# The scatter of the neighbouring expert unit moved amid and behind the w1 and w3 products in all units

### What does this kernel compute?

```python
w = softmax(top_v) * g_w                          # the two experts of a token
combine = sum(one_hot(expert_id, 16) * w[..., None], axis=1)
for e in range(16):
    he = silu(xt @ exp_w1[e]) * (xt @ exp_w3[e])
    out = out + combine[:, e:e + 1] * (he @ exp_w2[e])
x = x + g2 * out
```

### What was edited?

In the static units the scatter of unit k-1 now stands where the loop's units have it: on PE four pieces after the first half of the w1/w3 products, behind a wait for `ye` of unit k-1, and two pieces right behind the second half. On DVE the first two pieces are scaled and added ahead of the product that makes `hid`, in all units (the loop's and the last had three there), and the other four behind the sum of the slot weights.

```diff
 def unit(k, i, last=False):                       # DVE
-    early = i is not None or last
-    if early:
-        add_scattered(k - 1, 0, 3)
+    if i is not None or last or k > 0:
+        add_scattered(k - 1, 0, 2)
     dve.wait_ge(sil_ready, k + 1)
     tt(hid, hid, banks[0][T:2 * T, :], ALU.mult).then_inc(hid_ready, 1)
...
-        if k > 0:
-            add_scattered(k - 1, 0, 2)
     dve.wait_ge(swt_ready, k + 1)
...
-    if early:
-        add_scattered(k - 1, 3, 6)
-    elif k > 0:
+    if i is not None or last or k > 0:
         add_scattered(k - 1, 2, 6)
...
                                                   # PE, in unit()
-        if f == 3 and early:
+        if f == 3 and before is not None:
             pe.wait_ge(ye_ready, 2 * k)
             scatter(k - 1, before, 0, 4)
-        if f == 7 and early:
+        if f == 7 and before is not None:
             scatter(k - 1, before, 4, 6)
-    if before is not None and not early:
-        pe.wait_ge(ye_ready, 2 * k)
     pe.wait_ge(twice_ready, k + 1)
...
     mm.then_inc(map_turned, 1)
-    if before is not None and not early:
-        scatter(k - 1, before, 0, 4)
...
     mm.then_inc(h_turned, 1)
-    if before is not None and not early:
-        scatter(k - 1, before, 4, 6)
     pe.wait_ge(heT_ready, k + 1)
```

### Where does the old version spend its time?

One profiled execution on the slowest core, in us unless ns is written; L12 is line 12 of the kernel. 1 busy time (PEld: TensorE's weight loads), 2 busy tenths in 40 slices (PEclk: granted clock), 3 DMA queues, 4 the chain that ended last, 5 costly groups with the idle time before them and its releaser, 6 DMA issues.

```text
span 764.4 us, 9243 instructions
## 1 busy us (share of the span) xinstructions
PE 689.8 (90%) x3308; PEld 410.0 (54%) x3308; DVE 453.9 (59%) x907; ACT 261.0 (34%) x487; POOL 109.0 (14%) x82
## 2 busy tenths in 40 slices
PE   3699999998999869989998995899999999998993
PEld 0355654444555436778997784644454445433531
DVE  0464227888557466645217646259877757766477
ACT  1510148886455433434333324122122222212111
POOL 2330001000000193313545500000000000000000
PEclk9999999999999967999999998799999999999797
DMA  9993377566000600030446209599999999999942
GB/s 343 362 286 112 132 271 256 207 250 220 1 0 1 220 1 1 1 111 1 143 164 237 91 1 376 216 394 393 394 397 394 393 392 393 395 395 393 393 180 82
DMA packets 77163, 171.84 MB, mean 225 GB/s; under 512 B 3032, under 2 KB 5696, under 8 KB 77120
## 3 DMA queue, kind: packets, MB, share of 16 engines
q1 hardware_dynamic: 74496, 167.52, 59.2%
q0 software_dynamic: 688, 1.57, 0.9%
q10 hardware_dynamic: 1936, 2.18, 0.8%
HBM read 169.53 MB, written 1.73 MB: 224 GB/s over the span
## 4 chain that ended last, share of the span: by engine, by line
PE 40%; DVE 6%; DMA 4%; issue 2%; ACT 2%; SPq 0%; DVEq 0%; ACTq 0%
PE bank L1566 13%; PE bank L1605 7%; DVE mem L872 4%; PE bank L1345 3%; PE bank L1347 3%; PE bank L1346 3%; PE bank L1517 3%; DMA mem<-in_exp_w 2%; PE bank L1539 2%; DMA mem<-in_w_out 1%; PE bank L1527 1%; PE bank L1486 1%; PE bank L1595 1%; PE bank L1580 1%; ACT mem L821 1%
## 5 line engine op out<-in xcount | busy, mean ns | idle before, releaser
L872 DVE TENSOR_TENSOR mem<-mem 128x512 f32<-128x512 f32 (+12 forms) x281 | 160.0, 583 | 44.1 <-ACT mem L709 15.5
L1399 PE MATMUL bank<-mem 128*128 128x384 f32 x384 | 129.3, 493 | 2.9 <-DVE mem L872 2.9
L1566 PE MATMUL bank<-mem 128*64 128x512 f32 x272 | 123.0, 604 | 2.0 <-DMA mem<-in_exp_w 1.2
L1567 PE MATMUL bank<-mem 128*64 128x512 f32 x272 | 123.0, 604 | 0.0
L1399 PEld LDWEIGHTS bank<-mem 128*128 128x128 f32 x384 | 72.3, 192 | 57.5 <-issue 8.5
L872 DVE TENSOR_TENSOR mem<-bank,mem 128x512 f32<-128x512 f32 (+1 forms) x110 | 71.9, 679 | 30.1 <-PE bank L1347 12.3
L1566 PEld LDWEIGHTS bank<-mem 128*64 128x64 f32 x272 | 37.5, 140 | 80.6 <-issue 76.8
L605 POOL TENSOR_TENSOR ring_r<-mem,ring_r 128x1024 fp32r<-128x1024 f32 x28 | 68.7, 2477 | 83.7 <-ACT ring_r L669 83.4
L1605 PE MATMUL bank<-mem 128*64 128x512 f32 x272 | 63.6, 610 | 1.5 <-ACT mem L831 1.5
L841 ACT ACTIVATE ye<-bank,mem 64x512 fp32r<-64x512 f32 x34 | 23.2, 682 | 67.8 <-PE bank L1605 67.4
L872 DVE TENSOR_TENSOR mem<-mem,bank 64x512 f32<-64x512 f32 x17 | 11.8, 692 | 57.2 <-ACT mem L821 57.2
(11 more groups left out here) (224 smaller groups left out, 1121.6 us busy)
## 6 DMA issues: line engine op xcount, KB each, us to landing
mem<-in_exp_w SPq DMA_DIRECT2D x102, 1024.0 KB, 14.2
mem<-in_w_mod SPq DMA_DIRECT2D x12, 2048.0 KB, 8.6
mem<-in_w_in SPq DMA_DIRECT2D x8, 2048.0 KB, 7.6
mem<-in_w_o_rnn SPq DMA_DIRECT2D x2, 2048.0 KB, 10.3
mem<-in_w_out SPq DMA_DIRECT2D x2, 2048.0 KB, 9.3
mem<-in_x_sample SPq DMA_DIRECT2D x2, 1024.0 KB, 9.4
mem<-in_w_o_mla SPq DMA_DIRECT2D x1, 2048.0 KB, 7.5
mem<-in_w_in SPq DMA_DIRECT2D x1, 1536.0 KB, 27.0
```

The lines of the kernel that those rows point to most:

```text
L872: return dve.tensor_tensor(out, a, b, op, **kw)
L1399: mm = pe.matmul(b[:, 0:NTOK], w[:, f, P * (which % 4):P * (which % 4) + P], hT[:, f, :], start=(f == 0), stop=(f == KT - 1))
L1566: pe.matmul(banks[0][0:T, :], xk[:, f, :], w1[b][:, f, :], start=(f == 0), stop=(f == KT - 1))
L1567: mm = pe.matmul(banks[0][T:2 * T, :], xk[:, f, :], w3[b][:, f, :], start=(f == 0), stop=(f == KT - 1))
```

### How fast was the old version?

| what | value |
|---|---|
| median of the timed runs | 763.37 us |
| the profiled execution | 766.99 us, span 764.4 us |
| PE busy | 689.8 us (90%) |
| DVE busy | 453.9 us (59%) |
| ScalarE (ACT) busy | 261.0 us (34%) |
| w1/w3 products, L1566 and L1567, 272 each (16 pairs a unit, two at a time) | 604 ns each |
| w2 products, L1605, 272 (16 a unit) | 610 ns each |
| scatter products, L1539, 96 | 433 ns each |
| pieces of scaling on DVE, L872, from a bank | 679 ns each |
| transfers of expert weights, 102 of 1 MB | 14.2 us from issue to landing, median |
| granted clock of PE in the 40 slices | 9 tenths or more, but for slices 15 and 16 (6 and 7), 25 and 26 (8 and 7), 38 (7) and 40 (7) |

### Faster or slower?

The edit cost 1.3% of the run time.

The changed kernel took 775.61 us (median of 4 runs, 774.11 to 777.48), against 764.33 us before (4 runs, 763.32 to 769.76). Over all runs the ratio is 1.0134, 95% interval 1.0086 to 1.0181 (the two medians alone give 1.0148). The profiled execution after took 774.11 us and has a span of 772.3 us, 7.9 us over that of before. The two profiles lie closer together than the two medians, which are 11.3 us apart: the profile of before is 2.7 us above its median, that of after is the fastest of its runs.

The account below looks back on a forecast made before the run. It took gapless weight transfers (16.0 us a unit) as the limit, with PE caught up by unit 14, so only work behind 699.98 us counts: 763.4 - 2.2 = 761.2 us, range 757.5 to 765.5 us.

Parts of the forecast that it names:

- What it saves in units 1 to 13 becomes a longer wait for transfers: Expert stage, units 1 to 13: moved scatter products fill PE's wait for weights; the saving there is worth nothing.
- The slack: Expert stage: weights take 16.0 us a unit, PE's own work less; by unit 14 PE has caught up with the transfers.
- Unit 14: Behind the weights' landing at 699.98 us, silu to w2 shrinks from 4.46 to about 2.3 us, gaining about 2.2 us.
- The last two units: Behind unit 14: they already have this order and their weights land in time, so the 2.2 us gain reaches the end.
- The way to the other side: Early units: late ye halts PE, 3.4 us of products undone; buffers free late, transfers get gaps; about 768 us.
- The clock: Behind 700 us: a clock that falls earlier or later could move the end by 2 to 4 us either way.

### Why was the prediction wrong?

The prediction named 761.2 us (757.5 to 765.5), a gain of 2.2 us. The kernel took 775.61 us against 764.33 us: it got slower, by 1.34%.

**The main cause.** TensorE (PE), and not the transfer of weights, already set the pace of all static units but the last (before the change it waited for weights once, 1.2 us), and the change made its work longer in two ways, of about equal size. The first is a halt in the early units. PE now stops with half of the w1/w3 products undone until `ye`, the preceding unit's output, is there, and VectorE (DVE) made `ye` late, behind other work; these waits are 2.37 us in unit 2 and 2.17 us in unit 4. With `ye` made ahead of that work the changed kernel is only 0.58% slower than before (0.30 to 0.87), against 1.34% (0.86 to 1.81) without; the same edit in the kernel before changes nothing (0.11%, -0.11 to 0.32). With the old order in units 1 to 5 and the new one behind them the loss is 0.29%, with only units 1 to 5 changed it is 1.25%. The second way is 0.76 us more on PE in each static unit that gathers tokens for later ones, but for two in which PE had waited for DVE before. The profiles give both: at the end of unit 11 the changed kernel is 11.0 us behind, and 5.9 us with `ye` made first (both reckoned from the start of the experts).

**"What it saves in units 1 to 13 becomes a longer wait for transfers": this step failed.** The prediction let the moved products fill the time in which PE waits for weights. There was almost no such time: the kernel before waited for weights once, 1.2 us in unit 14. The transfers do need 16.0 us for a unit and PE only 14.66 us, but PE was still working on weights that had landed, and gave the pace until unit 14. Nor did PE save anything. Moving six scatter products takes their time out of the stretch behind silu and puts it amid the products, and PE is the engine that runs both. A unit with a gather went from 14.66 to 15.43 us. Of this, 0.4 us came because the two products that covered ScalarE's copy of the turned `hid` were gone (with these two put back a unit took 15.03 us). The other 0.36 us came with the new order of products: 0.10 us on the four scatter products, 0.15 us on the pair behind them, 0.11 us on the gather. Why these take longer there was not tested. The prediction looked only at the stretch between silu and w2 and never compared whole units. In units without a gather the balance is about even: 14.15 and 14.16 us after against 14.26 before, although the stretch itself is 2.17 us shorter.

**The slack was misjudged.** It was right that PE had caught up with the transfers by unit 14; its wait there was 1.2 us. That wait is all that the transfers could take up of an added delay, and the delay at the end of unit 13 was 10.88 us.

**Unit 14: the size of the stretch was right, its worth was not.** The prediction had 2.3 us from silu to w2 in place of 4.46; measured were 2.29. But its sum let this gain start from the landing of a weight transfer at 699.98 us. In the changed kernel unit 14 no longer stands there: its silu comes 10.77 us late. With unit 14 alone changed among the static units, w2 starts 1.54 us earlier and the time does not change (0.9992, 0.9969 to 1.0014). The rest of the 2.2 us is lost because PE waits 0.50 us for `ye` and the scatter products end only behind the landing.

**The last two units were taken as unchanged.** On PE they are, but on DVE only two pieces, in place of three, are now added ahead of `hid`. From the start of silu in the first of them to the end it is 34.0 us with the old order of DVE (two kernels) and 34.6 to 34.7 us with the new one (six). So some 0.7 us of the loss arises there. No run changed this order by itself.

**The way to the other side was named, with the wrong limit in it.** The prediction saw the late `ye` and the 3.4 us of products behind it, and let the queue of transfers absorb it, since it counted only what the transfers lose. They did lose little: by an estimate from their rates their last bytes came 1.7 us later, and PE waited for weights nowhere. But the delay of PE itself needs no detour over the weights. It reaches the end directly where PE's own chain sets the pace.

**The clock** was given 2 to 4 us either way, and in the two profiles it helped the changed kernel: w2 of unit 14 took 3.65 us, against 5.06 us before at a granted clock of 0.61 (708 to 712 us), a mix of 1.2 and 2.4 GHz. These 1.41 us, the 1.2 us of waiting for weights and 1.13 us in which PE had waited for DVE ahead of the last two scatter products are together about the 3.7 us by which the lag shrinks in unit 14 (10.88 to 7.19 us). So it is in part the luck of this pair of profiles that their ends are only 7.9 us apart, where the medians are 11.3 us apart.

### What carries over to other kernels?

- When work is moved along one engine's queue, compare the whole period of the loop before and after, not the stretch that gets shorter: what counts is which wait it covered where it was, and which it covers where it goes.
- A wait set amid a long product puts the undone half behind the producer. Look for the iterations in which that producer is late, even if they are few, and ask for the producer first.
- Ask of each stage how much its busiest engine waited for the other limit. Here PE waited for the transfers 1.2 us in all. A gain of PE only makes that wait longer (1.9 us in the kernel before with `ye` made earlier, at the same time), and a loss of PE beyond it lasts to the end.
- The slower rate alone does not tell the limit. The transfers need 16.0 us a unit and PE 14.66 us, but they had a head start, and PE set the pace up to unit 14.

### What did the hardware show besides?

The pace of PE behind a halt is not always full. In the run with two scatter products put back, PE waited 2.78 us for `ye` in unit 2. Timeline of PE (start, microseconds, what):

```profile
522.57 1.38 PE L1537 MATMUL bank<-ye,SWT 128*128 128x512 f32 x4 [2.78 <-DVE ye L880]
523.88 1.12 PE L1565 MATMUL bank<-mem 128*64 128x512 f32 x1
...
524.79 1.06 PE L1565 MATMUL bank<-mem 128*64 128x512 f32 x1
...
527.52 0.59 PE L1565 MATMUL bank<-mem 128*64 128x512 f32 x1
...
527.95 0.59 PE L1565 MATMUL bank<-mem 128*64 128x512 f32 x1
```

The first pairs start 0.85 to 0.91 us apart and later ones 0.43 us: the granted clock from 524 to 528 us is 0.65, a mix of 1.2 and 2.4 GHz. The step from unit 1 to unit 2 took 19.50 us there and 17.87 us in the full change, whose halt of 2.37 us was followed by a clock of 1.00. The same stands in unit 4: a halt of 2.60 us there, with a clock of 0.59 from 557 to 560 us behind it, and one of 2.17 us in the full change, with 1.00 from 558 to 562 us. The Trainium skill, page "TensorE: Matmul & The Clock Gate", section "HAM oscillation — how this bites in real kernels", describes this for waits of about 3 to 5 us for DMA between the tiles of a matmul, behind which the next tile starts at the low clock. The traces with 2.78 and 2.60 us of waiting for DVE show the same; those with 2.37 and 2.17 us show that a halt need not bring it.

The clock also fell without a halt. Windows of the kernel before, where PE runs the 48 small gather products of the loop's unit and then its w1/w3 products:

```profile
712.00:716.00 4.00, 4.00 (x32) 2.96 (x28) 3.39 (x5) 1.36 (x2) 0.00 (x0) 1.00 1.05 404
716.00:720.00 4.00, 4.00 (x27) 3.47 (x28) 0.00 (x0) 0.77 (x2) 0.00 (x0) 0.74 1.02 399
720.00:724.00 4.00, 4.00 (x12) 1.19 (x10) 0.00 (x0) 0.00 (x0) 0.00 (x0) 0.50 1.05 387
```

By the profile PE is busy all of the time, and yet the granted clock is 0.50, which is 1.2 GHz, from 720 to 724 us. "Busy" is to be read with care here: the same skill, page "Perfetto Trace Analysis", section "Tensor Engine Instruction (MATMUL, LD_WEIGHTS)", says that the end of a matmul in the trace is estimated, and the starts of the pairs, not their ends, gave the paces above. Such a spell showed in the loop's unit in all eight profiles: the lowest granted clock of a stretch of 5 us between 715 and 730 us was 0.50 to 0.75. Besides, in the three profiles in which unit 14 has the order of before, the clock fell already in its w2 products, which took 4.95 to 5.35 us; in the five with the changed order in unit 14 they took 3.65 us. In the former three PE had stood idle for 1.13 us just ahead of the last two scatter products, waiting for DVE. Whether this halt is the cause was not tried.
